# Paired gate matmuls on two row quarters, and one 4 KB run per partition for the decoding states, in a two-layer hybrid decoder step

### What is the reference?

```python
def gla_core(q, k, v, g, s0):
    # S_t = diag(exp(g_t)) S_{t-1} + k_t^T v_t ;  o_t = q_t S_t, in chunks
    ...
    b = jnp.cumsum(g, axis=3)
    q_dec = q * jnp.exp(b)
    k_dec = k * jnp.exp(-b)
    scores = jnp.where(causal, jnp.einsum('bhnid,bhnjd->bhnij', q_dec, k_dec), 0.0)
    o_intra = jnp.einsum('bhnij,bhnjv->bhniv', scores, v)
    kv = jnp.einsum('bhncd,bhncv->nbhdv', k * jnp.exp(b_last - b), v)
    ...
    o_inter = jnp.einsum('bhncd,nbhdv->bhncv', q_dec, s_prev)

def gla_mixer(x, s0, w_in, w_gate_up, b_gate, norm_g, w_o):
    q, k, v, r, gl = jnp.split(x @ w_in, ...)            # gl has rank 16
    log_a = jax.nn.log_sigmoid(gl @ w_gate_up + b_gate) / GLA_TAU
    ...
    o = o * lax.rsqrt(jnp.mean(jnp.square(o), axis=-1, keepdims=True) + RMS_EPS) * norm_g
    return (o * jax.nn.silu(r)) @ w_o, s

def trunk(x, ...):
    for i in range(DEPTH):
        h, s = gla_mixer(...) if i % N_MIXERS == 0 else conv_mixer(...)
        x = layer_norm(ALPHA * x + h, ln1_g[i], ln1_b[i])
        x = layer_norm(ALPHA * x + mlp(x, mlp_w_up[i], mlp_w_down[i]), ln2_g[i], ln2_b[i])
```

### What was edited?

The gate inputs are produced twice, on partitions 0 to 15 and 32 to 47, by a matmul with the 16 weight columns doubled (48 columns, 16 of them zero). The gate weights are loaded on the same two groups of partitions. At steps 0 and 2 the matmuls of two heads follow each other, one from each group of rows; steps 1 and 3 have none. ScalarE does the two Exps and then the two Lns. The decoding states, and the prompt's new state, lie partition-major in DRAM, so that each of the 128 partitions has one run of 4 KB where it had four of 1 KB.

```diff
--- before.py
+++ after.py
@@ -94,7 +94,7 @@
     din = lambda name, shape: nc.dram_tensor(name, list(shape), F32, kind="ExternalInput").ap()
     dout = lambda name, shape: nc.dram_tensor(name, list(shape), F32, kind="ExternalOutput").ap()
     xt = din("xt", (128, 16896))
-    sg = din("sg", (NSEQ, 4, 128, 256))
+    sg = din("sg", (NSEQ, 128, 4, 256))
     sct = din("sct", (128, 256))
     w_in0 = din("gla_w_in", (D, 3088))
     w_gu = din("gla_w_gate_up", (16, 512))
@@ -106,8 +106,8 @@
     prm_d = din("prm", (128, P_TOT))
     cst_d = din("cst", (128, C_TOT))
     yt = dout("yt", (128, 16896))
-    gp = dout("gp", (4, 128, 256))
-    gs = dout("gs", (NSEQ, 4, 128, 256))
+    gp = dout("gp", (128, 4, 256))
+    gs = dout("gs", (NSEQ, 128, 4, 256))
     cpt = dout("cpt", (128, 16))
     cst_out = dout("cst_o", (128, 256))
 
@@ -164,16 +164,18 @@
     kks = at("kks", (128, 4, NS), BF16, XF + 66560)
     els = at("els", (128, 4, NSEQ), F32, XF + 67072)
     seqm = at("seqm", (128, 16), F32, XF + 67328)
-    wg = at("wg", (16, 512), F32, LNR)
+
+    wg = at("wg", (48, 512), F32, LNR)
     scanm = at("scanm", (128, 512), BF16, LNR + 2048)
-    glw = at("glw", (128, NCH, 16), BF16, LNR + 3072)
+    glw1 = at("glw1", (128, NCH, 16), BF16, LNR + 3072)
+    glw = at("glw", (128, NCH, 48), BF16, LNR + 6144)
     cml = at("cml", (128, 4, 4, 2), F32, LNR + 3328)
     dlt = at("dlt", (128, 4, 5), F32, LNR + 3456)
     carg = at("carg", (128, 4, 4), F32, LNR + 3552)
     cn = [at("cn%d" % i, (128, 4, 4), F32, LNR + 3616 + 64 * i) for i in range(2)]
     elf = at("elf", (128, 4), F32, LNR + 3744)
     scf = at("scf", (128, 512), F32, LNR + 4096)
-    glT = at("glT", (16, 512), F32, LNR + 8192)
+    glT = at("glT", (48, 512), F32, LNR + 8192)
     caus = at("caus", (128, 128), F32, HH + 32768)
     idf = at("idf", (64, 64), F32, HH + 33280)
     csm = at("csm", (64, 64), F32, HH + 33536)
@@ -225,6 +227,7 @@
         return prm[:, first:first + NCH].unsqueeze(2).unsqueeze(3).to_broadcast([128, NCH, NSEQ, 4])
 
     sig = lambda name: Sig(nc, stack, name, values)
+    s_glw2 = sig("s_glw2")
     s_cst, s_glw, s_ms, s_prx, s_idb = sig("s_cst"), sig("s_glw"), sig("s_ms"), sig("s_prx"), sig("s_idb")
     s_xb = [sig("s_xb%d" % t) for t in range(5)]
     s_xf = [sig("s_xf%d" % t) for t in range(5)]
@@ -281,7 +284,7 @@
             n = NS if t == SMP else NT
             claim(b)
             for c in range(NCH):
-                ins = pe.matmul(pb[b][0:16, 0:n], lhsT=glw[:, c, :], rhs=xb[t][:, c, :], start=(c == 0), stop=(c == NCH - 1))
+                ins = pe.matmul(pb[b][0:48, 0:n], lhsT=glw[:, c, :], rhs=xb[t][:, c, :], start=(c == 0), stop=(c == NCH - 1))
             ins.then_inc(*s_glp.tick(t))
             held[b] = s_glT.got(t)
 
@@ -338,7 +341,7 @@
         pe.wait_ge(*s_ms.got())
         pe.wait_ge(*s_cst.got())
         pe.wait_ge(*s_idb.got())
-        pe.wait_ge(*s_glw.got())
+        pe.wait_ge(*s_glw2.got())
         rot = 0
         for u in range(4):
             pe.wait_ge(*s_xb[u].got())
@@ -368,15 +371,18 @@
                                         start=(c == 0), stop=(c == NCH - 1))
                     ins.then_inc(*s_qkp.tick(u, m))
                     held[b] = s_qk.got(u, m)
-                if k < 4:
+                if k in (0, 2):
                     if k == 0:
                         pe.wait_ge(*s_glT.got(u))
-                    b = rot % 3
-                    rot += 1
-                    claim(b)
-                    pe.matmul(pb[b][:, :], lhsT=wg[:, k * 128:(k + 1) * 128], rhs=glT[:, :], start=True,
-                              stop=True).then_inc(*s_gtp.tick(u, k))
-                    held[b] = s_e1.got(u, k)
+                    claim(rot % 3)
+                    claim((rot + 1) % 3)
+                    for h in (k, k + 1):
+                        b = rot % 3
+                        rot += 1
+                        q = 32 * (h % 2)
+                        pe.matmul(pb[b][:, :], lhsT=wg[q:q + 16, h * 128:(h + 1) * 128], rhs=glT[q:q + 16, :], start=True,
+                                  stop=True).then_inc(*s_gtp.tick(u, h))
+                        held[b] = s_e1.got(u, h)
                 if u == 3 and k == 4:
                     pe.wait_ge(*s_xb[SMP].got())
                     gl(SMP, rot % 3)
@@ -387,7 +393,7 @@
                     rot += 1
                     claim(b)
                     for h in range(4):
-                        ins = pe.matmul(pb[b][:, h * NS:(h + 1) * NS], lhsT=wg[:, h * 128:(h + 1) * 128], rhs=glT[:, 0:NS],
+                        ins = pe.matmul(pb[b][:, h * NS:(h + 1) * NS], lhsT=wg[0:16, h * 128:(h + 1) * 128], rhs=glT[0:16, 0:NS],
                                         start=True, stop=True)
                     ins.then_inc(*s_gtp.tick(SMP))
                     held[b] = s_e1.got(SMP)
@@ -620,7 +626,7 @@
                     if u:
                         act.wait_ge(*s_gtp.got(u - 1, 3))
                     act.wait_ge(*s_glp.got(u))
-                    act.activation(out=glT[:, :], in_=pb[b][0:16, :], func=AF.Copy).then_inc(*s_glT.tick(u))
+                    act.activation(out=glT[:, :], in_=pb[b][0:48, :], func=AF.Copy).then_inc(*s_glT.tick(u))
                 b, rot = rot % 3, rot + 1
                 if 4 <= k < 8:
                     blk = k - 4
@@ -628,20 +634,22 @@
                         act.wait_ge(*s_op.got(4 * (u - 2) + 3, 1))
                     act.wait_ge(*s_vp.got(u, blk, 1))
                     act.activation(out=vt[u % 2][:, blk, 512:1024], in_=pb[b][:, :], func=AF.Copy).then_inc(*s_vA.tick(u, blk))
-                if k < 4:
+                for h in {0: (0, 1), 2: (2, 3)}.get(k, ()):
                     b, rot = rot % 3, rot + 1
-                    gi = 4 * u + k
+                    gi = 4 * u + h
                     if gi >= 2:
                         act.wait_ge(*s_scan.got(gi - 2))
-                    act.wait_ge(*s_gtp.got(u, k))
-                    act.activation(out=e1[gi % 2][:, :], in_=pb[b][:, :], func=AF.Exp, scale=-1.0, bias=nbg(k)).then_inc(*s_e1.tick(u, k))
-                    act.wait_ge(*s_e1.got(u, k))
+                    act.wait_ge(*s_gtp.got(u, h))
+                    act.activation(out=e1[gi % 2][:, :], in_=pb[b][:, :], func=AF.Exp, scale=-1.0, bias=nbg(h)).then_inc(*s_e1.tick(u, h))
+                for h in {0: (0, 1), 2: (2, 3)}.get(k, ()):
+                    gi = 4 * u + h
+                    act.wait_ge(*s_e1.got(u, h))
                     act.activation(out=e1[gi % 2][:, :], in_=e1[gi % 2][:, :], func=AF.Ln, bias=1.0).then_inc(*s_sp.tick(gi))
                 if u == 3 and k == 4:
                     b, rot = rot % 3, rot + 1
                     act.wait_ge(*s_gtp.got(3, 3))
                     act.wait_ge(*s_glp.got(SMP))
-                    act.activation(out=glT[:, 0:NS], in_=pb[b][0:16, 0:NS], func=AF.Copy).then_inc(*s_glT.tick(SMP))
+                    act.activation(out=glT[:, 0:NS], in_=pb[b][0:48, 0:NS], func=AF.Copy).then_inc(*s_glT.tick(SMP))
                 if u == 3 and k == 6:
                     b, rot = rot % 3, rot + 1
                     act.wait_ge(*s_scan.got(14))
@@ -812,6 +820,7 @@
         dve.memset(ones_ln[:], 1.0 / 1024.0)
         dve.memset(ones_rms[:], 1.0 / 256.0)
         dve.memset(W[:], 0.0)
+        dve.memset(glw[:, :, 16:32], 0.0)
         dve.memset(dlt[:], 0.0)
         dve.memset(tails[0][:], 0.0).then_inc(*s_ms.tick())
         dve.wait_ge(*s_cst.got())
@@ -823,6 +832,9 @@
         dve.tensor_scalar(out=prx[:, 48:52], in0=prm[:, P_BG:P_BG + 4], scalar1=-1.0, scalar2=None, op0=ALU.mult).then_inc(*s_prx.tick())
         dve.tensor_copy(out=scanm[:], in_=scf[:])
         dve.tensor_copy(out=idb[:], in_=xbid[:]).then_inc(*s_idb.tick())
+        dve.wait_ge(*s_glw.got())
+        dve.tensor_copy(out=glw[:, :, 0:16], in_=glw1[:])
+        dve.tensor_copy(out=glw[:, :, 32:48], in_=glw1[:]).then_inc(*s_glw2.tick())
         dve.wait_ge(*s_idb.got())
         rot = 0
         for u in range(4):
@@ -835,7 +847,7 @@
                         dve.wait_ge(*s_op.got(4 * (u - 2) + 3, 1))
                     dve.wait_ge(*s_vp.got(u, k, 0))
                     dve.tensor_copy(out=vt[u % 2][:, k, 0:512], in_=pb[b][:, :]).then_inc(*s_vD.tick(u, k))
-                    rot += 1
+                    rot += 2 if k in (0, 2) else 0
                 elif k >= 8:
                     h, isk = divmod(k - 8, 2)
                     gi, m = 4 * u + h, h + 4 * isk
@@ -1095,7 +1107,7 @@
             lo, hi = (t * 4096, (t + 1) * 4096) if t < SMP else (16384, 16896)
             pool.dma_start(out=xb_all[:, lo:hi], in_=xt[:, lo:hi]).then_inc(*s_xb[t].tick(by=16))
 
-        pool.dma_start(out=glw[:], in_=w_in0[:, 3072:3088].rearrange("(k p) n -> p k n", p=128)).then_inc(*s_glw.tick(by=16))
+        pool.dma_start(out=glw1[:], in_=w_in0[:, 3072:3088].rearrange("(k p) n -> p k n", p=128)).then_inc(*s_glw.tick(by=16))
         load_x(0)
```

(15 more changed lines are left out.)

### What does the profiler show before the change?

The page is one execution under the profiler, slowest core; times in us unless marked ns, Lnnn a source line. Parts: engine busy times, 40 slices in busy tenths (PEclk is TensorE's granted clock), DMA queues, the critical chain, the costliest instruction groups (busy, mean ns, idle before and its releaser), DMA issues.

```text
span 1647.9 us, 25878 instructions; the slowest of 8 cores (1639.5 to 1647.9 us)
## 1 busy us (share of the span) xinstructions
PE 1553.1 (94%) x8718; PEld 732.8 (44%) x8718; DVE 872.1 (53%) x1358; ACT 572.4 (35%) x940; POOL 259.9 (16%) x266
## 2 busy tenths in 40 slices
PE   5999988899999999999999899999999999999993
PEld 1444544444444444444444345444444444444441
DVE  2556555558744443434368755668644443443377
ACT  2465682146510301302356322256401302202365
POOL 2100101322000000000264000175000000000362
PEclk9999999999999999999999999999999999999997
DMA  9323017995331133033113000091133033000013
GB/s 144 54 75 52 13 40 187 210 249 90 52 52 27 26 52 52 1 51 52 24 29 52 1 1 8 5 150 23 30 52 52 1 52 52 1 1 1 1 78 135
DMA packets 48673, 91.75 MB, mean 56 GB/s; under 512 B 2960, under 2 KB 22544, under 8 KB 46496
## 3 DMA queue, kind: packets, MB, share of 16 engines
q0 software_dynamic: 27760, 54.69, 20.9%
q1 hardware_dynamic: 20784, 35.40, 7.0%
HBM read 127.07 MB, written 17.70 MB: 88 GB/s over the span
## 4 chain that ended last, share of the span: by engine, by line
PE 77%; DVE 8%; issue 5%; DMA 5%; ACT 3%; POOL 1%; DVEq 1%; SPq 1%; ACTq 0%; POOLq 0%
PE pb L513 62%; DMA gs<-S 4%; PE pb L367 3%; DVE xf L990 3%; PE pb L357 2%; PE pb L518 2%; DVE xf L1000 2%; PE pb L428 2%; PE pb L564 1%; PE pb L566 1%; DMA scf<-cst 1%; PE pb L377 1%; PE pb L284 1%; ACT rst L717 0%; PE pb L470 0%
## 5 line engine op out<-in xcount | busy, mean ns | idle before, releaser
L513 PE MATMUL pb<-xb,ring 128*128 128x512 bf16 x2816 | 611.7, 379 | 4.3 <-DVE hq L1064 4.3
L513 PE MATMUL pb<-hq,ring 128*128 128x512 bf16 x2560 | 574.9, 380 | 0.0
L513 PEld LDWEIGHTS pb<-xb,ring 128*128 128x128 bf16 x2816 | 274.0, 98 | 336.4 <-issue 9.9
L513 PEld LDWEIGHTS pb<-hq,ring 128*128 128x128 bf16 x2560 | 250.1, 98 | 299.4 <-issue 1.8
L747 ACT ACTIVATE sqt<-pb 128x512 f32<-128x512 f32 x264 | 156.9, 595 | 606.4 <-PE pb L513 593.1
L1017 DVE SCALAR_TENSOR_TENSOR hq<-pb,sqt 128x512 bf16<-128x512 f32 x264 | 182.1, 691 | 254.0 <-ACT sqt L747 254.0
L1031 DVE TENSOR_TENSOR xf<-xf,pb 128x512 f32<-128x512 f32 x198 | 136.0, 687 | 169.0 <-PE pb L513 161.7
L1158 POOL TENSOR_SCALAR xb<-xf,prx 128x512 bf16<-128x512 f32 x96 | 152.0, 1585 | 299.6 <-DVE xf L1031 276.5
L1035 DVE SCALAR_TENSOR_TENSOR xf<-xf,prx,pb 128x512 f32<-128x512 f32 x96 | 71.7, 747 | 75.4 <-PE pb L513 75.2
L763 ACT ACTIVATE zsq<-xf,prx 128x512 bf16<-128x512 f32 x96 | 69.2, 721 | 91.5 <-DVE xf L1031 60.6
L1000 DVE TENSOR_TENSOR xf<-xf,rst 128x512 f32<-128x512 f32 x128 | 96.3, 753 | 0.0
(11 more groups left out here) (173 smaller groups left out, 1105.1 us busy)
## 6 DMA issues: line engine op xcount, KB each, us to landing
ring<-mlp_w_up POOLq DMA_DIRECT2D x8, 2048.0 KB, 17.2
ring<-mlp_w_down POOLq DMA_DIRECT2D x8, 2048.0 KB, 15.9
S<-sg SPq DMA_DIRECT2D x16, 512.0 KB, 7.4
xf<-xt SPq DMA_DIRECT2D x4, 2048.0 KB, 16.6
gs<-S SPq DMA_DIRECT2D x16, 512.0 KB, 12.0
yt<-xf SPq DMA_DIRECT2D x8, 1024.0 KB, 3.9
ring<-conv_w_in POOLq DMA_DIRECT2D x3, 2048.0 KB, 15.9
xb<-xt POOLq DMA_DIRECT2D x4, 1024.0 KB, 11.9
```

What stands on the lines that cost most here:

```text
L513: ins = pe.matmul(pb[b][:, :], lhsT=wts(name)[:, c, m * 128:(m + 1) * 128], rhs=src[:, c, :], start=(c == 0), stop=(c == NCH - 1))
```

### How fast was the old version?

| | |
|---|---|
| median of the runs | 1647.61 us (lowest 1645.75) |
| the profiled execution's own time | 1648.96 us |
| its span on the slowest core (core 4) | 1647.9 us |
| spans of the eight cores | 1639.5 to 1647.9 us, granted clock 0.987 to 0.990 |
| TensorE busy | 1553.1 us, 94% |
| VectorE, ScalarE, GpSimd busy | 53%, 35%, 16% |
| DMA packets | 48673, of them under 2 KB 22544 |
| hardware queue (states, x, y, constants) | 35.40 MB in 20784 packets |
| 512 KB state load, median to landing | 7.4 us |
| 512 KB state store, median to landing | 12.0 us |

### What was predicted before the run?

The prediction took TensorE, busy for 94% of the span, to bound the kernel. It summed 1647.6 - 4 (gate overlap) + 1 (start) + 1.5 (ScalarE's order) - 4 (states) = 1642 us, range 1634 to 1649 us.

### What happened to the run time?

About level: a run takes 0.22% less time than it did.

The changed kernel takes 1643.36 us (median of 22 runs), the kernel before 1646.58 us in runs beside it; the ratio is 0.9978, with a 95% interval of 0.9971 to 0.9985, so about 3.6 us are gone. The ratio leaves out executions in which the cores of one die ran visibly slower than those of the other; the medians, which hold them, differ by 3.2 us. The profiled execution took 1643.3 us.

What follows compares the result with a forecast made beforehand.

Steps and rivals of the forecast that it cites:

- Sum and direction: Whole kernel: faster, 1642 us; chance 0.02 of over 2% faster, 0.97 of within 2%, 0.01 of slower.
- The states bring 4 us: From 260 to 390 us, shorter state transfers remove most of TensorE's 3.7 us state wait and 1.3 us behind GpSimd: -4 us.
- A pair takes three passes of four, 0.5 us saved each: Gate matmuls: in-order issue lets only two of a pair's four passes overlap; about 0.5 us a pair, 4 us in all.
- TensorE sets the pace in the gate stage too: Gate stage: TensorE, busy for 94% of the span, bounds this stage as well; its gate products make 16.8 us.
- ScalarE's longer order costs 1.5 us at `sT`: Gates: one more 0.70 us activation ahead of the scan before sT returns 0.3 to 0.7 us in three tiles: +1.5 us.
- The start costs 1 us: Kernel start: one more small transfer ahead and two more copies behind lengthen TensorE's 19.3 us wait by about 1 us.
- Gates net -1.5 us: Gates in total: 4 us saved by overlap, less 1 us at the start and 1.5 us for ScalarE's order.
- The way to a slower kernel: Gates: no passes overlap and ScalarE's order costs every tile over 1 us at sT; with the start, 1651 us.

### Why the sum of the prediction came out right though most of its terms did not

The main cause of the 3.6 us is the layout of the stores of the new states (the sixteen samples' and the prompt's). With the stores alone in runs of 4 KB per partition the kernel before took 0.9984 of its time (interval 0.9975 to 0.9993), which is 2.6 us less; with loads and stores 0.9985; with the loads alone 0.9997 (0.9988 to 1.0007); with the gate pairs alone 1.0006 (0.9996 to 1.0016). The changed kernel took 0.9978.

- **Sum and direction: right.** Forecast 1642 us with 1634 to 1649, measured 1643.36 us. That the sum came so close is in part luck. Both parts were forecast too well, the gates at -1.5 us (alone they measured +1.0) and the states at -4 us (alone -2.5); the parts as measured add up to -1.5 us, and the two together measured -3.6 us. The intervals are wide enough for that gap, and a slowest core of eight need not add up; neither was told from the other. Within the gates two errors met: the pairs overlap more than forecast, and TensorE's waits ate more of it.
- **"The states bring 4 us": right place, size too large.** The step was that TensorE loses 3.7 us to a state that has not landed and 1.3 us behind GpSimd, which stands on the stores. With the new state layout alone both waits were gone, and 2.5 us were won (0.9985 of 1648.3 us), interval 0.8 to 4.1 us. The step that sized it read the slowest core of one execution. Four of the eight cores had such a wait, of 0.6 to 3.7 us; the metric is the slowest core, and what falls is its excess: the mean over the cores fell by 1.4 us, the slowest by 2.5 us. By which wait the stores hold up the slowest core is argued and not shown: with the loads alone no core waited for a state any more, and the slowest core, which had no wait for GpSimd either, took 1647.9 us in that execution. That stores rather than loads carry it could have been suspected from the chain of waits before, which went through stores of 11 to 20 us on the slowest core: the last loads are issued behind them, and GpSimd's next weight load and copies stand behind them too.
- **"A pair takes three passes of four, 0.5 us saved each": wrong.** The step was that only the second pass of one head and the first of the other can overlap. A pair took 1.06 to 1.11 us in the chain of waits, one head alone had taken 1.05 us: the heads overlap fully, also in their second passes. With both heads on one quarter of rows a pair took 1.92 us. TensorE's busy time in the gates fell from 17.9 to 9.0 us; in the chain, sixteen heads at 1.05 us against eight pairs at 1.06 to 1.11 us make about 8 us saved, where 4 us had been forecast. That tiles run weight loads and matmuls in parallel is what the Trainium skill, page "TensorEngine Tiling (Array Packing)", section "Key Properties", says, and this trace agrees, with 1.06 against 1.92 us.
- **"TensorE sets the pace in the gate stage too": wrong, and this is where the larger saving went.** With the pairs the gate stage ended at 197.8 us (mean of the eight cores), 197.2 us before; the three other kernels without pairs ended it at 197.6 to 197.8 us, the changed kernel in its second profile and the pairs alone at 198.1 us. So none of the 8 us reached the end of the stage. With both heads of a pair on one quarter of rows it ended at 199.8 us: the overlap is worth 2 us there, and the paired order costs about as much. Behind the pair comes a list of ScalarE and VectorE work (two Exps, two Lns, copies, a rescaling, a scan, a cast), which ends in the cast that frees the next PSUM bank (TensorE's results lie in three of them in rotation); the cast began 9.81 us after the gates' start, and 10.23 us before the change. On the core that was compared, TensorE's waits grew by 6.5 us: 1.5 at the start, 5.1 for a cast of `vt` (VectorE's copy of a block of v), 1.2 for the q and k weights, less 1.3 for `sT` (its masked attention scores). The rest went with the clock: behind a stand of 3.49 us the granted clock was 0.50, the 1.2 GHz level, for a stretch of 4 us and 0.75 in the next, where behind a stand of 1.03 us before the change it had been 0.63 and 0.94; from 60 to 200 us it was 0.95 in place of 0.98. As an estimate from these rows, 8 less 6.5 us and a stage that ended 0.3 us later leave about 2 us for it; 0.03 of 140 us, about 4 us, bounds it. The Trainium skill, page "TensorE: Matmul & The Clock Gate", section "What's actually happening", says that the throttled clock is the default state and that activity releases it; the trace agrees in that the half clock follows the stand.
- **"ScalarE's longer order costs 1.5 us at `sT`": wrong place.** The step was that one more Exp stands ahead of the scan behind which `sT` comes. The wait for `sT` fell, from 7.8 to 6.5 us; the cost came at the bank that the cast of `vt` frees. Putting Exp and Ln of each head back side by side moved the wait (`sT` 6.0 us, `vt` 8.0 us) and made nothing faster (0.9989 of the time before, 0.9978 with the order of the change).
- **"The start costs 1 us": right.** TensorE's first wait grew from 19.4 to 20.1 us as means of the eight cores, and to 20.8 us in the changed kernel's second profile.
- **Gates net -1.5 us: wrong sign by the point estimate.** Alone they measured +1.0 us, with an interval of -0.7 to +2.6 us.
- **The way to a slower kernel** was forecast at 1651 us without any gain from the states; with the 4 us forecast for them the same terms give about 1647 us. Neither of its conditions came: the passes overlapped, and the wait for `sT` fell.

What stays open is the 1.2 us between the changed kernel (0.9978, measured twice) and the states alone (0.9985); the intervals overlap. A part of it may come from a place that the change does not touch, told below. It is not shown that the pairs gain anything in the gates: their stage ended no earlier.

### What carries over to other kernels?

A TensorE saving in a stage counts only up to the next result that the other engines owe: follow the chain behind the saved instruction to the next bank that TensorE needs, and see whether that chain got shorter, since time that TensorE wins and then stands may also cost clock. With few PSUM banks in rotation, merging two users of a bank shifts which block waits for which reader. On eight cores, look at the waits of all of them, since the metric is the slowest: longer runs in the stores that stand ahead of loads cut the excess of the slowest core here, while the same change to the loads alone gained nothing clear of noise. And a wait read on the slowest core of one execution sizes that execution only.

### What did the runs show of the hardware that was not expected?

Two f32 matmuls of 16 rows on two row quarters take 1.06 us together, where one takes 1.05 us and two on the same quarter take 1.92 us.

The same bytes in stores of 4 KB runs left the DMA engines less busy: 0.81 in place of 0.89 from 250 to 400 us on one core, 0.82 in place of 0.85 as means of eight, at 202 GB/s in both on that core.

A stretch far behind the change also differed. It is the last down projection of the first layer's MLP with its LayerNorm, from one block of sample-tile matmuls to the next. In the five profiled executions with the paired order all eight cores took 75.4 us for it, also where the pair did not overlap; of the 32 cores in the four executions without it, 10 took 75.8 us and 22 took 77.4 to 77.5 us. Two rows of the chain of waits on core 4 bound that stretch, before and after:

```profile
808.85 1.87 PE pb L518 x64
886.31 1.87 PE pb L518 x64
```

```profile
803.02 1.87 PE pb L524 x64
878.41 1.87 PE pb L524 x64
```

In the LayerNorms there TensorE's longest wait for VectorE was 2.2 us without the pairs and 1.9 us with them, and on core 4 the granted clock fell in the window below before the change and not after it (windows, before and after):

```profile
850.00:860.00 10.00, 7.78 (x29) 3.15 (x28) 6.11 (x10) 5.65 (x9) 4.49 (x3) 0.83 0.01 2
```

```profile
850.00:860.00 10.00, 9.95 (x47) 4.47 (x46) 9.49 (x14) 6.29 (x10) 7.15 (x6) 1.00 0.01 2
```

The granted clock fell in this stretch on each of the 22 slower cores and on none of the 10. Why the wait is 0.3 us shorter with the pairs was not tried; the instructions of that stretch are the same in both kernels. It is a difference of up to 2 us that a comparison of totals would have put down to the gates. A part of it is given back: in the next stretch, up to the following block of sample-tile matmuls, the granted clock fell on 16 of the 40 cores with the paired order and on none of the 32 without, and those 16 took 134.5 us where the others took 133.5 us.
